# Shorter routing before a mixture of experts, a row of scales requested by another engine, and a warm-up of other widths

### What does this kernel compute?

```python
def pool_mixer(h, w, scale):
    ...
    for g, win in enumerate(POOL_WINDOWS):
        ...
        outs.append(mean - hf[:, :, g])
    p = jnp.stack(outs, axis=2).astype(h.dtype)
    y = jnp.einsum('bsgc,gcd->bsgd', p, w).reshape(B, S, D)
    return y * scale

def hier_moe(x, w_group, b_group, w_router, b_router, w_gate, w_up, w_down):
    ...
    logit_g = (xt @ w_group + b_group).astype(F32)
    prob_g = jax.nn.softmax(logit_g, -1)
    g_sel = jnp.argmax(logit_g, -1)
    gate_g = jnp.take_along_axis(prob_g, g_sel[:, None], -1)
    logit_e = (xt @ w_router + b_router).astype(F32).reshape(n_tok, N_GROUPS, EXPERTS_PER_GROUP)
    logit_e = jnp.take_along_axis(logit_e, g_sel[:, None, None], 1)[:, 0]
    top_v, top_i = lax.top_k(jax.nn.softmax(logit_e, -1), TOP_K_IN_GROUP)
    top_v = top_v / jnp.sum(top_v, -1, keepdims=True)
    ...
    for g in range(N_GROUPS):
        e = slice(g * EXPERTS_PER_GROUP, (g + 1) * EXPERTS_PER_GROUP)
        h = jax.nn.silu(jnp.einsum('nd,edf->nef', xt, w_gate[e])) * jnp.einsum('nd,edf->nef', xt, w_up[e])
        h = h * combine[:, g, :, None].astype(h.dtype)
        y = y + jnp.einsum('nef,efd->nd', h, w_down[e])
```

### What was edited?

The row of scales is asked for by ScalarE after it has issued the square of the first input tile, no more by SyncE ahead of the fourth tile. The warm-up is 12 products of 512 columns and 15 of 256, in place of 20 of 512. In the pooling mixer the second tile's turn stands behind the first group of the last tile's products, not behind the second. In the routing, the group comparison is folded into the selections, of which each is one instruction per tile; logit products replace fillers between the two turns of the last tile; the sums of the earlier tiles are made ahead of the wait for the selection; `index` is written by an instruction of its own instead of a copy; and GpSimd's wait for it stands behind its wait for the turned rows.

```diff
--- before.py
+++ after.py
@@ -385,7 +385,6 @@
                     load_tile(1)
                     load_tile(2)
                     load_unit(sp, 0)
-                    sp.dma_start(scale_row[:, :], rows[0:1, :].broadcast_to([P, D])).then_inc(row_here, 16)
                     load_tile(3)
                     load_unit(sp, 1)
                     sp.dma_start(cst[:, :], consts[:, :]).then_inc(consts_here, 16)
@@ -404,6 +403,8 @@
                         act.wait_ge(tile_here[t], 16)
                         act.sem_inc(b.added, 1)
                         square_tile(act, b, t, t, xs[:, t, :])
+                        if t == 0:
+                            act.dma_start(scale_row[:, :], rows[0:1, :].broadcast_to([P, D])).then_inc(row_here, 16)
                         act.wait_ge(b.summed, t + 1)
                         act.activation(rstd[:, 4 + t:5 + t], rstd[:, t:t + 1], ACT.Sqrt, bias=spare[:, 1:2],
                                        scale=1.0 / D).then_inc(b.rooted, 1)
@@ -507,8 +508,9 @@
                 @block.tensor
                 def _(pe):
                     pe.wait_ge(warmed, 2)
-                    for _ in range(20):
-                        pe.matmul(PS[:, 7, :], warm[:, 0:P], warm[:, :], start=True, stop=True)
+                    for n in range(27):
+                        width = 512 if n < 12 else 256
+                        pe.matmul(PS[:, 7, 0:width], warm[:, 0:P], warm[:, 0:width], start=True, stop=True)
                     pe.wait_ge(tables_here, 16)
                     for t in range(T):
                         pe.wait_ge(scaled, t + 1)
@@ -532,7 +534,7 @@
                                 mm = product(pe, PS[:, 2 * t + g // 2, (g % 2) * 256:(g % 2 + 1) * 256],
                                              AH[:, c, t * P:(t + 1) * P], AL[:, c, t * P:(t + 1) * P],
                                              WH[:, 0, w], WL[:, 0, w], k == 0, k == 1)
-                            if t == T - 1 and g == 1:
+                            if t == T - 1 and g == 0:
                                 turn_tile(pe, f, 1, 1, rows_g)
                         mm.then_inc(mixed if t < T - 1 else unit_used, 1)
                         if t == 2:
@@ -2330,7 +2332,6 @@
             m.L = early("route_logits", [P, T, 20])
             m.ahead = early("route_ahead", [P, 2, 10, 4, 4])
             m.rank = early("route_rank", [P, T, 5, 4])
-            m.group = early("route_group", [P, T, G])
             m.chosen = early("route_chosen", [P, 2, T, E])
             m.named = early("route_named", [P, 2, T, E])
             m.met = early("route_met", [P, 2 * T, E])
@@ -2522,22 +2523,22 @@
                         mm = unit_half(3, last, j, half)
                     mm.then_inc(unit_used if half else made, 1)
                 turn_x(last, 0)
-                keep_busy(pe, 0, 2, WH[:, (u0 + 3) % SLOTS, :])
+                logits(2, 0)
                 turn_x(last, 1)
-                for t in (2, last):
-                    logits(t, 0)
-                    logits(t, 1)
+                logits(2, 1)
+                logits(last, 0)
+                logits(last, 1)
                 table(0)
-                keep_busy(pe, 0, 2)
+                for t in range(2):
+                    pe.matmul(PS[:, 5, 0:3 * E].rearrange("p (a e) -> p a e", e=E), m.ones_r[:, :],
+                              m.both[:, t:t + 1, :].broadcast_to([P, 3, E]), start=(t == 0), stop=False)
+                keep_busy(pe, 0, 1)
                 pe.wait_ge(selected, 3)
                 pe.matmul(PS[:, 5, 0:3 * E], m.before_r[:, :], m.both[:, 2:5, :].rearrange("p t e -> p (t e)"),
-                          start=True, stop=False)
-                for back in range(1, T + 1):
-                    at = max(0, 2 - back)
-                    n = 3 - max(0, back - 2)
-                    mm = pe.matmul(PS[:, 5, (3 - n) * E:3 * E], m.ones_r[:, :],
-                                   m.both[:, at:at + n, :].rearrange("p t e -> p (t e)"), start=False, stop=(back == T))
-                mm.then_inc(ranked, 1)
+                          start=False, stop=False)
+                pe.matmul(PS[:, 5, E:3 * E].rearrange("p (a e) -> p a e", e=E), m.ones_r[:, :],
+                          m.both[:, 2:3, :].broadcast_to([P, 2, E]), start=False, stop=False)
+                pe.matmul(PS[:, 5, 2 * E:3 * E], m.ones_r[:, :], m.both[:, 3, :], start=False, stop=True).then_inc(ranked, 1)
                 keep_busy(pe, 0, 5)
                 table(1).then_inc(tabled, 1)
                 keep_busy(pe, 0, 9)
@@ -2646,13 +2647,17 @@
                                            fours.unsqueeze(3).broadcast_to([P, 10, 4, 4]), ALU.subtract))
                     then(dve.tensor_tensor(D16, D16, const("order").unsqueeze(1).broadcast_to([P, 10, 16]), ALU.is_ge))
                     then(dve.tensor_reduce(m.rank[:, ts, :, :].rearrange("p t g e -> p (t g) e"), D4, AX_X, ALU.add))
-                    then(dve.tensor_scalar(m.group[:, ts, :], m.rank[:, ts, 0, :], 0.0, None, ALU.is_equal))
-                    group = m.group[:, ts, :].unsqueeze(3).broadcast_to([P, 2, G, 4])
-                    dve.scalar_tensor_tensor(m.both[:, ts, :].rearrange("p t (g e) -> p t g e", g=G), m.rank[:, ts, 1:5, :],
-                                             1.5, group, ALU.is_lt, ALU.mult).then_inc(selected, 1)
+                    def ranked_as(out, t, limit, kind):
+                        return dve.scalar_tensor_tensor(out.rearrange("p (g e) -> p g e", g=G), m.rank[:, t, 1:5, :], limit,
+                                                        m.rank[:, t, 0, :].unsqueeze(2).broadcast_to([P, G, 4]), kind,
+                                                        ALU.is_gt)
+
+                    for t in (2 * pair, 2 * pair + 1):
+                        ins = ranked_as(m.both[:, t, :], t, 1.5, ALU.is_lt)
+                    ins.then_inc(selected, 1)
                     for k in range(2):
-                        ins = dve.scalar_tensor_tensor(m.chosen[:, k, ts, :].rearrange("p t (g e) -> p t g e", g=G),
-                                                       m.rank[:, ts, 1:5, :], float(k), group, ALU.is_equal, ALU.mult)
+                        for t in (2 * pair, 2 * pair + 1):
+                            ins = ranked_as(m.chosen[:, k, t, :], t, float(k), ALU.is_equal)
                     then(ins)
                     for k in range(2):
                         ins = dve.tensor_tensor(m.named[:, pair, 2 * k:2 * k + 2, :], m.chosen[:, k, ts, :],
@@ -2735,9 +2740,10 @@
                 dve.wait_ge(tabled, 1)
                 then(dve.tensor_scalar(m.nothing[:, :], PS[:, 3, 0:ROUNDS * E], 0.0, const("nobody"), ALU.is_equal,
                                        ALU.mult))
-                then(dve.scalar_tensor_tensor(m.slot_index[:, 0:ROUNDS, :].rearrange("p r e -> p (r e)"),
-                                              PS[:, 3, 0:ROUNDS * E], -1.0, m.nothing[:, :], ALU.add, ALU.add))
-                dve.tensor_copy(m.index[:, :], m.slot_index[:, 0, :]).then_inc(index_ready, 1)
+                dve.scalar_tensor_tensor(m.index[:, :], PS[:, 3, 0:E], -1.0, m.nothing[:, 0:E], ALU.add,
+                                         ALU.add).then_inc(index_ready, 1)
+                dve.scalar_tensor_tensor(m.slot_index[:, 0:ROUNDS, :].rearrange("p r e -> p (r e)"),
+                                         PS[:, 3, 0:ROUNDS * E], -1.0, m.nothing[:, :], ALU.add, ALU.add)
 
                 then(dve.tensor_tensor(m.met[:, :, :].rearrange("p (k t) e -> p k t e", k=2), m.chosen[:, :, :, :],
                                        m.L[:, :, G:G + E].unsqueeze(1).broadcast_to([P, 2, T, E]), ALU.mult))
@@ -3027,6 +3033,9 @@
                     def gather(n):
                         pool.wait_ge(rows_turned, E * r + n + 1)
                         pool.sem_inc(gather_allowed, 1)
+                        if n == 0:
+                            pool.wait_ge(index_ready, r + 1)
+                            pool.sem_inc(gather_allowed, 1)
                         if n < 2:
                             pool.indirect_dma_start(found[:, n % 2, :], None, moe_rows[:, :],
                                                     bass.IndirectOffsetOnAxis(index[:, n:n + 1], 0)
@@ -3037,7 +3046,6 @@
                                                     bounds_check=bound, oob_is_err=False
                                                     ).then_inc(row_gathered[n % 2], 16)
 
-                    pool.wait_ge(index_ready, r + 1)
                     for n in range(4):
                         gather(n)
                     for n in range(E):
```

### What did one profiled run look like?

How to read it: one execution, slowest core, us unless ns; L and a number is a source line. 1 busy time by engine, 2 the same in 40 slices (tenths; PEclk the granted TensorE clock), 3 DMA queues, 4 the chain that set the end, 5 groups by cost and what they waited for, 6 DMA issues and landing times.

```text
span 1499.6 us, 23784 instructions
## 1 busy us (share of the span) xinstructions
PE 1473.1 (98%) x8735; PEld 1276.9 (85%) x8735; DVE 1021.9 (68%) x1272; ACT 798.3 (53%) x1239; POOL 404.2 (27%) x247
## 2 busy tenths in 40 slices
PE   9999999999999999999999999999999999999997
PEld 8999999788987789999998888888667878888875
DVE  7499999443575335799995326435684699998885
ACT  6445555232455424555554225433782478788774
POOL 0577777000000003688771000000120012222211
PEclk9999999999999999999999999999999899999999
DMA  6222333323230022223333322322005599999994
GB/s 254 85 80 87 112 100 105 133 85 106 87 130 2 22 106 85 84 84 112 112 102 123 112 99 85 106 108 85 29 1 215 209 338 391 392 395 393 388 370 125
DMA packets 36215, 226.27 MB, mean 151 GB/s; under 512 B 5271, under 2 KB 5527, under 8 KB 11824
## 3 DMA queue, kind: packets, MB, share of 16 engines
q1 hardware_dynamic: 31392, 212.06, 37.7%
q0 software_dynamic: 4608, 13.22, 3.8%
q10 hardware_dynamic: 144, 0.03, 0.0%
HBM read 215.22 MB, written 13.63 MB: 153 GB/s over the span
## 4 chain that ended last, share of the span: by engine, by line
PE 57%; DMA 3%; DVE 3%; ACT 1%; issue 1%; DVEq 0%; ACTq 0%; POOLq 0%; SPq 0%
PE PS L269 17%; PE PS L271 17%; PE PS L270 17%; DMA eraw<-experts 3%; PE PS L2091 1%; PE PS L2102 1%; PE PS L2111 1%; PE PS L2825 1%; PE PS L278 1%; DVE WEL L2959 1%; PE PS L1865 0%; PE PS L2472 0%; PE PS L310 0%; DMA out<-X,expert_index 0%; PE PS L2848 0%
## 5 line engine op out<-in xcount | busy, mean ns | idle before, releaser
L264 DVE TENSOR_TENSOR WL<-raw,WH 128x2048 fp32r<-128x2048 f32 x53 | 124.6, 2351 | 223.5 <-ACT WH L259 223.3
L2959 DVE TENSOR_TENSOR WEL<-eraw,WEH 128x2048 fp32r<-128x2048 f32 x96 | 217.5, 2288 | 19.9 <-ACT WEH L2896 19.9
L259 ACT ACTIVATE WH<-raw 128x2048 fp32r<-128x2048 f32 x51 | 97.7, 1915 | 225.7 <-PE PS L271 225.7
L2896 ACT ACTIVATE WEH<-eraw 128x2048 fp32r<-128x2048 f32 x96 | 182.1, 1914 | 31.0 <-DMA eraw<-experts 17.7
L269 PE MATMUL PS<-AH,WL 128*128 128x256 f32 (+1 forms) x624 | 185.4, 297 | 0.8 <-DVE WL L929 0.3
L271 PE MATMUL PS<-AH,WH 128*128 128x256 f32 (+1 forms) x624 | 183.5, 294 | 0.0
L270 PE MATMUL PS<-AL,WH 128*128 128x256 f32 (+1 forms) x624 | 183.3, 294 | 0.0
L929 DVE TENSOR_TENSOR WL<-plain,WH 128x512 fp32r<-128x512 f32 x136 | 153.2, 1126 | 21.3 <-ACT WH L816 18.9
L269 PE MATMUL PS<-WH,AL 128*128 128x512 f32 (+2 forms) x416 | 155.1, 373 | 1.5 <-DVE AL L2304 1.1
L271 PE MATMUL PS<-WH,AH 128*128 128x512 f32 (+2 forms) x416 | 152.6, 367 | 0.0
L270 PE MATMUL PS<-WL,AH 128*128 128x512 f32 (+2 forms) x416 | 152.6, 367 | 0.0
(11 more groups left out here) (389 smaller groups left out, 3707.8 us busy)
## 6 DMA issues: line engine op xcount, KB each, us to landing
eraw<-experts SPq DMA_DIRECT2D x96, 1024.0 KB, 15.2
raw<-stream SPq DMA_DIRECT2D x94, 1024.0 KB, 4.8
out<-X SPq DMA_DIRECT2D x5, 512.0 KB, 7.3
moe_rows<-moe_rows_g SPq DMA_DIRECT2D x5, 512.0 KB, 7.0
X<-x SPq DMA_DIRECT2D x4, 512.0 KB, 6.0
ffn_row<-rows SPq DMA_DIRECT2D x2, 512.0 KB, 9.9
final_row<-rows SPq DMA_DIRECT2D x2, 512.0 KB, 5.9
cst<-consts SPq DMA_DIRECT2D x1, 739.5 KB, 13.5
```

The lines of the kernel that those rows point to most:

```text
L259: act.activation(WH[:, u % SLOTS, :], raw[:, u % SLOTS, :], ACT.Copy).then_inc(unit_hi, 1)
L264: dve.tensor_tensor(WL[:, u % SLOTS, :], raw[:, u % SLOTS, :], WH[:, u % SLOTS, :].bitcast(F32), ALU.subtract).then_inc(unit_lo, 1)
L2896: act.activation(WEH[:, k % ESLOTS, :], eraw[:, k % ERAW, :], ACT.Copy).then_inc(unit_hi, 1)
L2959: dve.tensor_tensor(WEL[:, k % ESLOTS, :], eraw[:, k % ERAW, :], WEH[:, k % ESLOTS, :].bitcast(F32), ALU.subtract).then_inc(unit_lo, 1)
```

### What were the times without the change?

| what | value |
|---|---|
| median of three executions | 1504.28 us (1503.77 to 1504.38) |
| the profiled execution, its own time / span of its trace | 1504.57 / 1499.6 us |
| TensorE busy | 1473.1 us (98% of the span) |
| VectorE, ScalarE, GpSimd busy | 1021.9, 798.3, 404.2 us |
| TensorE from 0 to 5 us | 8 products, busy 3.50 us, granted clock 1.00 |
| TensorE from 5 to 8 us | 13 products, busy 3.00 us, granted clock 1.00 |
| DMA from 5 to 8, 8 to 10 and 10 to 15 us | 429, 418 and 392 GB/s |
| granted clock from 1180 to 1190 us, and from 1190 to 1200 us | 0.82, then 0.67 |
| granted clock from 1200 to 1220 us | 1.00 |
| first product of the experts | at 1201.84 us |

### Did it help?

New time over old: 0.9953, so close to no change.

| | before | after |
|---|---|---|
| median over the executions | 1504.74 us (1503.77 to 1508.77) | 1498.57 us (1497.94 to 1499.00) |
| ratio, with its 95% interval | | 0.9953 (0.9942 to 0.9963) |
| the profiled execution: time / span / difference | 1504.57 / 1499.6 / 4.97 us | 1498.88 / 1497.1 / 1.78 us |

The kernel is 0.47% faster. Of the 5.7 us between the two profiled executions only 2.5 us lie within the spans; 3.2 us (4.97 less 1.78) were taken outside, where no traced instruction of an engine stands.

The account below looks back on a forecast made before the run. The prediction took TensorE's products, filling most of the 1,504 us, as untouched. Routing (0.8 to 1.0 us), the start (at most 0.23) and nothing for the warm-up summed to 1.1 us less: 1503.2 us, range 1501.9 to 1504.5.

Parts of the forecast that it names:

- The 27 products have nearly the length of the 20: Warm-up at the start: the new products take about as long as the old, so no gain or loss was counted.
- the opening premise: Whole kernel: two short stretches change, TensorE's products filling most of 1,504 us stay untouched, so only a few small terms.
- Routing: Stretch that chooses experts and gathers their rows: shorter chain of waits, 0.8 to 1.0 us gained in sum.
- eight logit products for two fillers: Routing, between the last tile's turns: logit products due anyway replace two fillers of 0.46 us, about 0.4 us gained.
- a comparison and two of five counting products less: Routing, around the choice: two fewer summing products behind it, 0.4 us; separate group comparison gone, 0.1 us after half is returned.
- the four instructions for two: Routing, VectorE: four `chosen` instructions where it did two, so it comes free with the ranks; 0.1 us taken off.
- the copy of the list and the wait of GpSimd: Routing, before the gather: the extra index copy leaves the path and GpSimd has one wait fewer, 0.1 to 0.3 us gained.
- Start: Kernel's beginning: about nothing from the scale row's other queue, at most 0.23 us from the second tile's earlier turn.
- the row's queue: Start: requesting the scale row elsewhere gains about nothing, since the same bytes still precede the last input tile.
- the earlier turn of the second tile: Start, pooling mixer: can remove at most the 0.23 us idle at 35.95.
- The way to be slower that was named: Start: narrow warm-up products leave TensorE at 0.43 us a product, pooling takes 4 us longer, 1508 us; chance of slower 0.04.

### Why was the prediction wrong?

**The main cause.** The change is 6.2 us faster (1504.74 to 1498.57 us, ratio 0.9953), and the prediction had 1.1. About 4.9 of the 6.2 us come from the warm-up, but not from what it computes: it has seven products more than the old one (each a weight load and a multiplication), and they shift the rest of TensorE's program against the 16 KB blocks in which its instructions are fetched. With the new warm-up alone the kernel took 1500.34 us against 1505.19; with 18 wide and 9 very narrow products, again 27, it took 1500.48; with the old 20 put back into the changed kernel it took 1503.91. Two waits disappear, 1.6 us and 3.0 us, and both are read as waits for a block:

- At the end of TensorE's loop over the first feed-forward layer it stood idle for 1.4 to 1.8 us in each of the five kernels without the seven products ahead, and not at all in the three with them. Without them no block comes from 70 to 262 us, when the loop is about to end; with them one more comes in its first pass (two packets from 60 to 90 us, not one). When the warm-up ends doesn't decide it: with the old 20 products in the changed kernel pooling began at 8.82 us and the idle was there, with the new 27 it began at 8.69 us and there was none.
- At the end of the program the kernel before fetched one more block, 2.5 us after VectorE's last instruction had started, and the execution took 4.4 to 5.4 us more than its span. In the changed kernel no block comes there, and the rest is 1.8 us. Seven products placed behind both feed-forward layers brought this to 1.8 us too and left the idle at the loop's end. So it goes with the number of products in the whole program: the kernels with three fewer than before, or as many, spent 4.8 to 5.6 us outside (medians), those with four more (the whole change: seven more in the warm-up, three fewer in the routing) or seven more 1.8 us. The idle goes with what lies ahead of the loop.

The Trainium skill, in "Runtime: NRT & Kernel Launch", section "Instruction fetch mechanics", says that instructions are refilled in 16 KiB blocks, that crossing into the next is mostly hidden, and that a taken branch to a target outside the current window forces a fetch and a stall. The packets agree in size (0.79 MB in 48), and most of them cost nothing visible; the 1.61 us stood where a loop ended. Two things stay open. Where exactly the block's border lies was not varied in single steps. And the products that were added were narrow in every kernel, in the warm-up as behind the loops, so that seven wide products would do the same is argued from the blocks and not shown.

**"The 27 products have nearly the length of the 20", so no term for them.** This is the step that failed, and with it the opening premise that the rest of TensorE's work is untouched, so that only a few small terms can come. The sum put the warm-up at nothing, and it measured 4.9 us. I priced the products by their columns and took no account of their number. The length itself is no miss that the traces can show: the 27 take 7.3 to 7.4 us, the 20 took 6.69 in the profile before but 6.4 to 7.5 in the five traces that have them, as the first 8 to 13 of the wide ones run at the slow pace of 0.43 us. Whatever the length costs is small: the mixing products begin at 21.14 us with the new warm-up alone, before at 20.92. Both signs stood in the profile before: 1.61 us of idle with the releaser "issue" ahead of unchanged code, and 4.97 us between the execution's time and its span. I looked at neither, since the change's lines were elsewhere.

**Routing, 0.8 to 1.0 us.** (The terms as written add up to 0.9 to 1.1.) The size was about right in the trace (1.2 us), the parts were not. From the first turn of the last tile to its logits on VectorE it took 4.58 us, before 5.26 (0.7 gained; eight logit products for two fillers, 0.4 expected). From there to the slots it took 2.48 us, before 3.07 (0.6 gained; a comparison and two of five counting products less, 0.4 expected, once the four instructions for two are taken off). From the table's arithmetic to the gather it took 1.84 us, before 1.76: the copy of the list and the wait of GpSimd, together 0.1 to 0.3 in the prediction, brought nothing. From the gather to the turn of its rows it is 4.55 us in both. Alone, the routing's edits were not measurably faster (1504.57 against 1505.19 us, ratio 0.9998, 0.9989 to 1.0008): besides the TensorE block, two more instruction blocks on another queue came behind the span's end, and the time outside the span was 5.1 to 6.0 us, before 4.4 to 5.4.

**Start: nothing from the row's queue, at most 0.23 us from the earlier turn of the second tile.** Too small in the trace. The 0.23 us of idle did go. Besides, with the row asked for by ScalarE the last input tile is squared 8.8 to 8.9 us after the first in three kernels, against 9.2 to 9.3 in five: 0.35 us that I had ruled out, by reckoning that the same bytes go ahead of it. With only these two edits the kernel took 1503.99 us against 1505.19 (0.9993, 0.9983 to 1.0002), so the measured time does not settle how much of it arrives.

**What was given back.** The first experts' product came 3.2 us earlier, the last 2.6: in the experts' stage ScalarE waits 23.1 us for weights from memory, before 17.7. I had carried the gain to the end in full. In the sum this 0.6 us is small beside the 4.9 that were missed.

**The way to be slower that was named** (the narrow products leave TensorE at its first pace, 0.43 us for 512 columns) did not come: the 12 wide products of the new warm-up ran at that pace, the first of the 15 of 256 columns took 0.2 us, and those behind it took 0.11 to 0.14 us each, half of the 0.23 us that 512 columns take at the fast pace. The profile's granted clock doesn't show this step; it reads 1.00 from the start, at both paces.

### What carries over to other kernels?

Before costing a change by its operations, look at two places in the profile that no line of the change names: idle time of the busiest engine whose releaser is "issue", above all behind a loop, and the difference between the execution's time and its span. An edit that changes the number of instructions ahead of a loop or in the whole program can move either; here it was 1.4 to 1.8 us and 3.0 us. A gain of that size should be tried again with the same number of instructions made in another way before it is credited to the edit. Fillers that hold the clock are not interchangeable: where eight of 16 columns stood in place of one of 512, the clock stayed at its low level more than 4 us longer (in the one trace there is), and the span was 3.2 us longer at the median.

### What did the runs show of the hardware?

- The wait for instructions at a loop's end: 1.61 us before, 1.37 to 1.83 us in the four others that had it, zero in three kernels, with no other edit in common than seven products more in the warm-up, ahead of the loop.
- Where a block was fetched at the program's end, the time outside the span was 3.0 us longer (medians of 4.83 and 1.81 us), and where two smaller blocks came beside it, in the two kernels with the shorter routing and the old warm-up, another 0.5 to 0.8 us.
- Very narrow products cost more than their columns: at the end of the warm-up of 18 wide products and 9 of 16 columns, the 9 took 0.9 us, 0.1 us each, while a product of 256 columns took 0.12 us.
- The same 20 wide products took 6.42 to 7.48 us in five traces: TensorE does a first part of them at 0.43 us each and the rest at 0.23 us (512 columns at 1.2 and at 2.4 GHz), and the change came after 8 to 13 of them.
- In the kernel with the new warm-up alone a block also came late, at 1486 us, while the last scatter was still under way (the span ends at 1498.5), and its time outside the span is 1.8 us: in this place the block cost nothing that shows.
